# The triangular inverses of the delta-rule chunks, made for all chunks at once on DVE during the input projection

**Trace summary.** How to read it: one execution, slowest core, us unless ns; L and a number is a source line. 1 busy time by engine, 2 the same in 40 slices (tenths; PEclk the granted TensorE clock), 3 DMA queues, 4 the chain that set the end, 5 groups by cost and what they waited for, 6 DMA issues and landing times.

```text
span 3799.2 us, 78549 instructions
## 1 busy us (share of the span) xinstructions
PE 3503.0 (92%) x34920; PEld 2740.5 (72%) x34920; DVE 1139.5 (30%) x1948; ACT 1260.4 (33%) x2025; POOL 1660.6 (44%) x1308
## 2 busy tenths in 40 slices
PE   6988988999987999999998799899999879989997
PEld 4637976887853897788784388678788449858875
DVE  2545431000255443100025445200013545420002
ACT  3353233223245223322334422332323442232232
POOL 3305445554431543555442245355454225445543
PEclk8998999999999999999999899999999989999999
DMA  3200002332310001233231000123333000013323
GB/s 117 78 1 14 4 24 74 99 94 85 99 56 12 4 4 40 78 98 93 90 93 37 12 4 4 45 83 99 91 91 94 25 12 4 4 55 95 97 87 99
DMA packets 63183, 218.01 MB, mean 57 GB/s; under 512 B 7424, under 2 KB 7424, under 8 KB 62848
## 3 DMA queue, kind: packets, MB, share of 16 engines
q1 hardware_dynamic: 61808, 210.89, 18.0%
q10 hardware_dynamic: 1040, 2.10, 0.2%
HBM read 208.77 MB, written 4.19 MB: 56 GB/s over the span
## 4 chain that ended last, share of the span: by engine, by line
PE 81%; DVE 11%; ACT 3%; POOL 3%; issue 2%; DMA 1%; DVEq 0%; SPq 0%; ACTq 0%; POOLq 0%
PE bank L1094 17%; PE bank L1096 17%; PE bank L1095 17%; PE bank L1242 16%; PE bank L1194 3%; PE bank L1251 3%; PE bank L1168 2%; PE bank L1267 2%; PE bank L1076 2%; DVE T L977 1%; DVE stat L864 1%; PE bank L1208 1%; POOL Wlo L642 1%; PE bank L1184 1%; DVE PEXP L883 1%
## 5 line engine op out<-in xcount | busy, mean ns | idle before, releaser
L642 POOL TENSOR_TENSOR Wlo<-Wraw,Whi 128x1024 fp32r<-128x1024 f32 (+2 forms) x400 | 935.9, 2340 | 1049.0 <-ACT Whi L381 1049.0
L1094 PE MATMUL bank<-H_hi,Whi 128*128 128x512 f32 x2304 | 920.2, 399 | 86.3 <-POOL H_lo L647 63.2
L1095 PE MATMUL bank<-H_lo,Whi 128*128 128x512 f32 x2304 | 907.8, 394 | 0.0
L1096 PE MATMUL bank<-H_hi,Wlo 128*128 128x512 f32 x2304 | 907.1, 394 | 0.0
L381 ACT ACTIVATE Whi<-Wraw 128x1024 fp32r<-128x1024 f32 (+2 forms) x400 | 412.8, 1033 | 1334.7 <-PE bank L1096 1316.5
L1094 PEld LDWEIGHTS bank<-H_hi,Whi 128*128 128x128 f32 x2304 | 438.1, 190 | 205.6 <-POOL H_lo L647 61.1
L1096 PEld LDWEIGHTS bank<-H_hi,Wlo 128*128 128x128 f32 x2304 | 439.2, 191 | 93.3
L1095 PEld LDWEIGHTS bank<-H_lo,Whi 128*128 128x128 f32 x2304 | 439.7, 191 | 92.0 <-issue 3.8
L717 POOL TENSOR_TENSOR ml<-am,C 128x256 f32<-128x256 f32 x384 | 277.8, 748 | 370.5 <-DVE am L944 358.5
L1043 DVE TENSOR_TENSOR tmp<-SG,bank 128x512 f32<-128x512 f32 x88 | 60.5, 687 | 896.3 <-PE bank L1096 896.3
L1094 PE MATMUL bank<-A_hi,Whi 128*128 128x512 f32 x704 | 278.9, 396 | 1.4
(11 more groups left out here) (150 smaller groups left out, 4404.4 us busy)
## 6 DMA issues: line engine op xcount, KB each, us to landing
Wraw<-w_gu SPq DMA_DIRECT2D x176, 512.0 KB, 3.6
Wraw<-w_in SPq DMA_DIRECT2D x80, 512.0 KB, 3.6
Wraw<-w_down SPq DMA_DIRECT2D x64, 448.0 KB, 3.3
Wraw<-w_out SPq DMA_DIRECT2D x32, 512.0 KB, 3.6
Wraw<-w_down SPq DMA_DIRECT2D x32, 512.0 KB, 3.5
Wraw<-w_q SPq DMA_DIRECT2D x8, 512.0 KB, 3.6
out<-tmp SPq DMA_DIRECT2D x16, 256.0 KB, 2.0
X<-xT SPq DMA_DIRECT2D x1, 2048.0 KB, 10.0
```

The source lines that it names most:

```text
L642: e.tensor_tensor(Wlo[:, slot, 0:width], Wraw[:, slot, 0:width], Whi[:, slot, 0:width].bitcast(F32), ALU.subtract).then_inc(w_lo, 1)
L1094: e.matmul(out_, w[0], a[0], start=first, stop=False)
L1095: e.matmul(out_, w[0], a[1], start=False, stop=False)
L1096: return e.matmul(out_, w[1], a[0], start=False, stop=last)
```

**Timings so far.**

| | us |
|---|---|
| median of 3 runs | 3800.02 (3788.6 to 3829.45) |
| profiled execution, own time | 3801.04 |
| its span from first to last instruction | 3799.2 |
| PE busy (matmul) | 3503.0 (92%) |
| POOL busy | 1660.6 (44%) |
| ACT busy | 1260.4 (33%) |
| DVE busy | 1139.5 (30%) |

**Reference program.**

```python
decay = exp(where(incl, gc[..., :, None] - gc[..., None, :], -inf))   # gc: running sum of the gate g in a chunk
kb = k * beta[..., None]
m = where(strict, einsum('bhnid,bhnjd->bhnij', kb, k) * decay, 0.0)
rhs = concatenate([v * beta[..., None], kb * exp(gc)[..., None]], axis=-1)
sol = triangular_solve(m, rhs, left_side=True, lower=True, unit_diagonal=True)
u, w = sol[..., :DV], sol[..., DV:]
attn = einsum('bhnid,bhnjd->bhnij', q, k) * decay
def step(state, inp):                                                  # scan over the 8 chunks
    v_new = u_c - w_c @ state
    o = qg_c @ state + attn_c @ v_new
    return state * gl_c[..., None, None] + kg_c.T @ v_new, o
```

**Modification.** All that does not depend on the state is taken out of the scan.

The 128 problems are cut into 256 of 32x32, two diagonal blocks of each: one per partition and direction. During tiles 9 to 19 of the input projection DVE brings the blocks to that layout by 8 transposes (`by_problem`), and inverts all at once by elimination: 31 steps `eliminate(k)` of two instructions each, on at most 512 elements per partition, with the inverse in PSUM (`INV_AT` says after which tile which steps stand). ACT copies the inverses out, DVE puts them back by 12 transposes (`inverse_back`), of which 8 stand in the first pair of heads of the attention, and the last level (32 to 64) is made by 256 products of 32x32 on PE, in two blocks between the pairs of heads (`level5_first`, `level5_second`), with copies by ACT.

Gates, decays, norms of q and k and the Gram products K K and K Q of all chunks move into the input projection too. Its tiles are made in another order (`W_TILE`), and it is from there on one PE program of tiles with short products between them. Natural (transposed) v and k are made by PE beside the up-projections. The copies of `KH` go from DVE to ACT; the staging by POOL falls away.

The scan step holds per direction: T v and kw T (`solve`, one step ahead), w S, kg v_new, and the output pair. DVE makes v_new and the new state, ACT the copy of the solution, POOL scaled keys and the scaled state.

For room, the decayed queries take the other sequence's half of `X` and the K K products this sequence's half. So SP writes the other sequence's 2 MB to DRAM early in the pass (from the second on), ahead of the parameters and weight block 2, loads this sequence's 2 MB back during attention, and the other's after the scan.

```diff
-LEVELS = 6
+HALF = CH // 2
...
+W_TILE = (3, 8, 9, 10, 11, 0, 1, 2, 4, 5, 6, 7, *range(12, W_IN))
...
+INV_AT = {12: (0, 4), 13: (4, 7), 14: (7, 10), 15: (10, 12), 16: (12, 16), 17: (16, 19), 18: (19, 24), 19: (24, 31)}
...
+                if it:
+                    e.dma_start(spill[1 - s].rearrange("k p t -> p k t"), X[:, 1 - s, :, :]).then_inc(x_spilled, 16)
...
+                e.wait_ge(y5_psum, it * 2 + 2)
+                past(e, x_spilled, 16 * it)
+                own = (spill if L else xT)[s]
+                e.dma_start(X[:, s, :, :], own.rearrange("k p t -> p k t")).then_inc(x_loaded[s], 16)
+                loads(B_OUT, W_OUT, w_out, BW, 1)
...
+                for d in range(2):
+                    e.wait_ge(gs[d]["o_psum"], it * NCH + NCH)
+                other = (spill if it else xT)[1 - s]
+                e.dma_start(X[:, 1 - s, :, :], other.rearrange("k p t -> p k t")).then_inc(x_loaded[1 - s], 16)
...
+                def head_rsqrt(i0, n, b0, width):
+                    e.wait_ge(head_sum, it * 12 + i0 + n)
+                    both = psum[:, b0:b0 + n, :]
+                    e.activation(both, both, ACT.Ln, scale=1.0 / width, bias=c("eps")).then_inc(head_ln, 1)
+                    e.wait_ge(head_ln, it * 6 + (i0 + n) // 2)
+                    e.activation(both, both, ACT.Exp, scale=-0.5).then_inc(head_rstd, 1)
+                def gate_exps(d):
+                    for h in range(4):
+                        i = d * 4 + h
+                        e.wait_ge(gcb_psum, it * 8 + i + 1)
+                        if i == 0:
+                            past(e, x_spilled, 16 * it)
+                        e.activation(QG[:, d, chunks(h), :, :].rearrange("p n q t -> p (n q t)"), bank[2 + h], ACT.Exp)\
+                            .then_inc(eg_ready, 1)
...
+                    elif t == 4:
+                        decay_exps(0)
+                        head_rsqrt(0, 2, 6, 1)
+                    elif t == 5:
+                        head_squares(PT_K + 2, 2, sq)
+                        gate_exps(1)
+                    elif t == 6:
+                        decay_exps(1)
+                        head_rsqrt(2, 2, 6, 1)
...
+                e.wait_ge(tile_ready, t0 + W_IN)
+                for d in range(2):
+                    e.memset(TT[d][:, :, :], 0.0).then_inc(tt_zero, 1)
...
+                def by_problem(d):
+                    for p in range(2):
+                        for b in range(2):
+                            rows = quad(p, b)
+                            e.wait_ge(kk_ready, it * 8 + 8)
+                            dst = INV_A[rows, d, :, :]
+                            if d:
+                                dst = dst.rearrange("p r c -> p c r")
+                            e.transpose(dst, KK[rows, d, :, cols_of(b)].rearrange("p u i -> p i u")).then_inc(inv_step, 1)
+                def identity():
+                    e.wait_ge(kk_ready, it * 8 + 8)
+                    e.memset(BINV.rearrange("p d r c -> p (d r c)"), 0.0).then_inc(inv_step, 1)
+                    e.wait_ge(inv_step, it * INV + 9)
+                    e.memset(psum[:, 2:6, :].rearrange("p b t -> p (b t)").rearrange("p (d x) -> p d x", d=2)
+                             [:, :, 0:HALF * HALF:HALF + 1], 1.0).then_inc(inv_step, 1)
+                def eliminate(k):
+                    n, m = HALF - 1 - k, k + 1
+                    prod = INV_T[:, 0:2 * n * m].rearrange("p (d r c) -> p d r c", d=2, r=n)
+                    e.wait_ge(inv_step, it * INV + 10 + 2 * k)
+                    e.tensor_tensor(prod, INV_A[:, :, k + 1:, k].unsqueeze(3).to_broadcast([P, 2, n, m]),
+                                    BINV[:, :, k, 0:m].unsqueeze(2).to_broadcast([P, 2, n, m]), ALU.mult)\
+                        .then_inc(inv_step, 1)
+                    e.wait_ge(inv_step, it * INV + 11 + 2 * k)
+                    below = BINV[:, :, k + 1:, 0:m]
+                    e.tensor_tensor(below, below, prod, ALU.subtract).then_inc(inv_step, 1)
...
+                    elif t == 9:
+                        for h in range(2):
+                            key_products(h)
+                    elif t == 10:
+                        for h in range(2, 4):
+                            key_products(h)
+                        by_problem(0)
+                    elif t == 11:
+                        by_problem(1)
+                        identity()
...
+                    elif t == 17:
+                        for h in range(2):
+                            query_products(h)
+                    elif t == 18:
+                        for h in range(2, 4):
+                            query_products(h)
+                    if t in INV_AT:
+                        for k in range(*INV_AT[t]):
+                            eliminate(k)
                 normalise(PRJ[:, PT_KVLAT, :], PAR[:, C_KVN:C_KVN + 1], None, L_LAT + 2, LAT[:, 4, :])
                 e.wait_ge(tile_ready, t0 + W_IN)
...
+                            if first:
+                                inverse_back(4 + odd * 4 + j)
...
+                def gate_rows(d):
+                    for h in range(4):
+                        if d:
+                            e.wait_ge(dtb_ready, it * 8 + h + 1)
+                        for n in range(2):
+                            for q in range(PAIRS):
+                                for p in range(2):
+                                    rows = slice(p * CH, p * CH + CH)
+                                    own = GT[rows, 2 * h + n, d * PAIRS + q:d * PAIRS + q + 1].to_broadcast([CH, CH])
+                                    mm = e.matmul(bank[2 + h][rows, (n * PAIRS + q) * CH:(n * PAIRS + q + 1) * CH], own,
+                                                  c(f"upto{d}", rows), start=True, stop=True)
+                        mm.then_inc(gcb_psum, 1)
...
+                    elif t == 3:
+                        gate_sums()
+                        gate_rows(0)
+                    elif t == 4:
+                        e.wait_ge(gc_ready, it + 1)
+                        e.wait_ge(cols_exp, it + 1)
+                        head_sums(0, 2, sq, 6)
+                    elif t == 5:
+                        gate_rows(1)
+                    elif t == 6:
+                        e.wait_ge(l2_ready, it * 8 + 2)
+                        head_sums(2, 2, sq, 6)
+                    elif t == 8:
...
+                def level5_first():
+                    KK = XK[s]
+                    e.wait_ge(tt_ready, it * 12 + 12)
+                    for half in range(2):
+                        for u in range(16 * half, 16 * half + 16):
+                            for d in range(2):
+                                for p in range(2):
+                                    rows, to = quad(p, d), quad(p, 1 - d)
+                                    mm = e.matmul(bank[half][to, (u % 16) * HALF:(u % 16 + 1) * HALF],
+                                                  KK[rows, d, u, cols_of(1 - d)], TN[rows, u, :], start=True, stop=True)
+                        mm.then_inc(y5_psum, 1)
...
+                attend(0, False)
+                level5_first()
+                attend(1, False)
+                level5_second()
...
+                solve(0)
+                for n in range(NCH):
+                    st, buf = it * NCH + n, n % 2
                     for d in range(2):
                         g, q = gdn[d], gs[d]
+                        e.wait_ge(q["uw_ready"], st + 1)
+                        e.wait_ge(q["state_new"], st + 1)
+                        heads(pairs(bank[4 * d + 1][:, 0:SW]), g["uw"][:, buf, 1, :, :], g["st"][:, buf, :, :])\
+                            .then_inc(q["ws_psum"], 1)
+                    if n + 1 < NCH:
+                        solve(n + 1)
                     for d in range(2):
                         g, q = gdn[d], gs[d]
+                        e.wait_ge(q["vn_ready"], st + 1)
+                        heads(pairs(bank[4 * d + 2][:, 0:SW]), g["kg"][:, buf, :, :], g["vn"]).then_inc(q["su_psum"], 1)
                     for d in range(2):
                         g, q = gdn[d], gs[d]
+                        chunk = (NCH - 1) - n if d else n
+                        e.wait_ge(qg_ready, it * 8 + 8)
+                        past(e, q["o_added"], st)
+                        pair_sum(pairs(bank[4 * d + 3][:, 0:SW]), g["st"][:, buf, :, :], XG[1 - s][:, d, chunk, :, :],
+                                 g["vn"], DTB[:, d, chunk, :, :]).then_inc(q["o_psum"], 1)
+                head_sums(8, 4, SQO, 2)
```

902 lines of the change are left out of this document (472 added, 430 removed).

**After the run.** Change in run time: -9.7%.

The changed kernel takes 3423.9 us (median of 4 runs, 3420.9 to 3428.8) against 3797.0 us: ratio 0.903, 95% interval 0.900 to 0.905. The forecast was 3385 us, 39 us too low, in its range. The profiled execution has a span of 3418.8 us.

A forecast was written before the change was run, and what follows sets the result against it. PE was taken as the bound, the scan being a queue of small matmuls with round trips to ACT and DVE. 4 x (-193 + 53 + 4 + 26) + 22 = -418 from 3801, forecast 3385 us, range 3270 to 3530.

The forecast's parts named there:

- Prelude and scan: From attention's end to the output norm: 242.3 us become 49.5, PE bounding steps of 5.63 us; -193 us a pass.
- scan as a chain: Rival, chance 0.07: hand-overs show in the scan, a step is 8.5 us, +23 us a pass, 3477 us.
- Input projection: Tile 0 to first rotary embedding: added PE products, waits and DVE's longer list bring the embedding to 170 us; +53 us.
- clock +4: Input projection: tiles behind PE waits run at a lower granted clock; +4 us a pass, estimate, 0 to 20.
- DMA: Weight block 2 queues behind the 2 MB write-out, its tile starts 7.5 us late; +22 us over three passes.
- Transposes: DVE's 20 transposes a pass, taken at 1.24 us each from other operations' slope; upper end 2.77 us each, +31 us.
- Attention: Transposes +6 (one hides in a head's longest idle time, others delay scaling), last-level blocks +7 and +13; +26 us a pass.
- Last-level blocks: In attention, last level of the inverse: 128 matmuls twice, 7.5 us of PE each, at 0.0587 us a matmul.
- Hidden waits: Rival, chance 0.12: ACT and DVE run ahead better in the input projection, only PE's own products remain; 3271 us.
- the cold projection: Rival, chance 0.11: waits keep the input projection's clock at half, 44 us a pass, 3561 us; sign: clock under 0.8.
- short runs on DVE: Rival, chance 0.05: each short elimination row costs a restart, slower from 52 ns a run; 3981 us at 75 ns.
- a second 1.28 us for each load: Rival, chance 0.03: a drain behind each ACT table load in the projection, +17 us a pass, 3453 us.

The follow-up runs named there:

- experiment 4: Changed kernel with every solve of the scan issued twice over, same operands and result: 3485.4 us, ratio 0.919.
- experiment 2: Changed kernel with the eight transposes of the input projection left out, replaced by one clearing of their target (outputs wrong): 3387.6 us, ratio 0.894.
- experiment 5: Changed kernel with the key-value latent's norm ahead of the last seven elimination steps and POOL's clearing behind two block differences: 3383.5 us, ratio 0.888.
- experiment 8: Changed kernel with each direction's four 32x1024 transposes in the input projection made one of 128x1024 and two of 32x1024: 3407.3 us, ratio 0.894.
- experiment 1: Changed kernel with the eight 32x1024 transposes in the first two heads of attention cut to 32x32 (outputs wrong): 3350.6 us, ratio 0.884.
- experiment 7: Changed kernel with attention's eight transposes spread, two ahead of it and six in heads 2 to 4; last-level blocks a pair later: 3353.0 us, ratio 0.880.
- experiment 3: Changed kernel with the write-out of the other sequence's X issued behind weight blocks 2 and 3: 3409.5 us, ratio 0.898.
- experiment 9: Changed kernel with later write-out, earlier norm, spread transposes and copies, and wide transposes both ways together, nothing left out: 3272.5 us, ratio 0.849.

**Why the prediction was right.**

**Prelude and scan** (-193): -191.7. The step is right to 0.03 us, and experiment 4 shows why: PE's 96 products set it and nothing else does. POOL's operations were cheaper than I took them (0.61 us for 256 elements, not 0.75), which did not matter. The rival "scan as a chain" is dead.

**Input projection** (+53, clock +4, DMA +7.5): +62.9, of which 3.0 are block 2. That the total of 64.5 came out within 1.6 us is luck: it hides three errors. DVE's list ends at 1047.6 - 879.1 = 168.5 us after tile 0; I had 159.5. Block 2 makes 3.0 of the 9, and eight transposes at 2.0 instead of 1.24 make 6.2, which is less than the 8 us that experiment 2 found to be on the path. The clock term was not needed: PE waits 30 us, at a clock of 0.93, but in front of a DVE that is the bound, slow tiles cost nothing (argued; no run isolates the clock). So +4 for the clock and 4.5 too much for block 2 stood where 6.2 for the transposes and 1.1 for the tail belonged. The tail behind the list was 11.5 us (forecast 10.4), step by step as listed, and in experiment 5 its wait of 7.56 us went by order alone.

**Transposes: the mis-sized term.** I had 1.24 us with an upper end of 2.77, and took the lower value, from the slope of the other operations; it measured 2.02, 0.78 more, or 1.8 ns an element beyond the 0.15 fixed, against the slope's 1.04. The Trainium skill (Vector Engine (DVE) Microarchitecture Reference, 3.8) has the front end sustain one element per cycle and lane; the rows here, 2.02 us, disagree with the estimate of 1.07 us that the prediction drew from it for float32. The Trainium skill (VectorE: DVE Perf Modes, The three transpose paths) has 128x128 transposed as a grid of independent 32x32 blocks. That the blocks of all four groups of partitions cost no more than those of one is what experiment 8 shows: 2015 ns for 128 partitions, 2032 for 32.

**Attention** (+26): +35.6. Its three parts: transposes +6 forecast, +17.4 measured for the first pair (41.9 against 24.5), of which experiment 1 gives 15.9 to the transposes together with the slower clock that came with them; first block +7, measured 4.6; second block with ACT's copies +13, measured 10.4. The remaining 3.2 lie in the other three pairs; 2.2 of them went with the transposes too (experiment 1 shortens attention by 18.1, the first pair by 15.9), by a way that was not traced further. The step that failed is the sentence that one transpose in a head hides in the longest idle time and only the others delay a scaling, at 1.24 us each: each took 2.0, and the 15.9 us of experiment 1 leave room for none of the eight to have hidden. The loop of a head goes maximum, exponential, scaling, PE and back, with waits of 0.2 to 1.6 us but for one, so each of the four put its 2.0 us into it. The 3.16 us of the earlier trace rows would have held one each, had they been put ahead of that maximum and not behind it; experiment 7 does that with one in each of heads 2 to 4, and puts a second ahead of the 1.61 us wait.

**Last-level blocks.** I took 0.0587 us for a 32x32 product, as for 64x64. 128 of them take 4.6 us, 0.036 each, and with the issue gap taken out 2.5, 0.020 each, a third of 0.0587. They stand at four positions of the array, and matmuls at different positions run concurrently by the Trainium skill (TensorE: Matmul & The Clock Gate, Part 3: Packing small matmuls). The trace agrees in kind with its 0.020 us, but no run has them all at one position, so how much of the third is due to that and how much to their smaller size is not shown.

**DMA** (+22): 9. The mechanism, block 2 late behind the write-out, held, and the landings follow the order of issue (experiment 3). The size did not: I added 10 and 3.6 us, where 8.4 and 1.1 were measured.

**Up-projections** (0) and rest (0): +3.1 and -3.1. The first comes in part from the order of the tail: with the norm early it is 1 to 2 us less. The second I did not follow up.

The sum for the pass was 9.4 us off: 9.6 in attention, 3.1 in the up-projections, 1.3 in the scan, less 1.6 in the projection and 3.1 in the rest. Four times 9.4 is 38 us, nearly all of the 39 by which the forecast was too low, and attention alone accounts for it.

**Rivals.** Hidden waits would have given 3271, and the combined kernel of experiment 9 reaches that, but only by moving things; the cold projection needed a clock under 0.8 (it was 0.93); short runs on DVE cost nothing, with 0.23 us for rows of one element. The activation behind a table load started 1.29 to 1.30 us after the load's start again, wherever it waited for nothing else, so a second 1.28 us for each load is not there.

**What to carry to other kernels.**

When work moves to an idle engine, ask where in its queue there is an idle time as long as one piece, and put the piece ahead of the wait, not behind it: the same eight transposes cost some 70 us in one place and, by the medians, 2 us in others. When an engine becomes the last of a stage, look at what is queued behind its last instruction that needs none of it; here two moved statements were worth 40 us. A new kind of instruction is priced between bounds: the middle of mine (2.0 us) would have been right, the slope of the other operations was not.
